# A recurrent layer's chunks go from 16 to 32 tokens, and their triangular inverses from TensorE to VectorE

### What is the reference?

```python
def rwkv_pool_mixer(h, w_in, mu, ...):
    y = h @ w_in                                  # 528 x 1024 @ 1024 x 2304
    ...
    r, k, v, wd, ad, gd = jnp.split(ys, RWKV_SPLITS, axis=-1)
    wlog = -jax.nn.softplus(-(w0 + jnp.tanh(wd) @ w_up).astype(f32)) - 0.5
    decay = jnp.exp(-jnp.exp(wlog))
    a = jax.nn.sigmoid((a0 + ad @ a_up).astype(f32))
    ...
    o = rwkv7_scan(rf, dec, kf, vf, kk, a_h)
    ...
    z = jnp.einsum('blgc,gcd->blgd', d, pool_w.astype(f32))   # d: four window means over time
    return jnp.concatenate([o, z], axis=-1) @ w_out

def rwkv7_scan(r, decay, k, v, kk, a):
    def step(S, inp):
        r_t, w_t, k_t, v_t, kk_t, a_t = inp
        sa = jnp.einsum('bhvk,bhk->bhv', S, -kk_t)
        S = (S * w_t[:, :, None, :]
             + sa[..., None] * (kk_t * a_t)[:, :, None, :]
             + v_t[..., None] * k_t[:, :, None, :])
        o = jnp.einsum('bhvk,bhk->bhv', S, r_t)
        return S, o
    ...
    _, o = lax.scan(step, S0, xs)
```

### Which lines change?

Chunks have 32 tokens (the first one the 16 meta tokens), 17 in all. The products whose triangles are inverted are formed ahead of the loop by `grams_pe`, all heads and chunks, into `grams`. Eight DMAs write them to DRAM in rows of 32 numbers, and another brings them back as `Np`, one 32 x 32 matrix of one head and chunk in each of 128 partitions. `invert` solves all 128 at once on VectorE by 31 outer products, each a multiply and an add; the 8 matrices of the meta chunk are done by GpSimd. The inverses go back over DRAM into `Tc`, in rows of 32 numbers, and `blocks_of` spreads a chunk's into block form `Tb`. The loop itself keeps one product with `Tb`. Both DMA trips stand on SyncE's queue between weight slabs. The window means move into the loop, the cumulated decay becomes a scan, and the `dense_pe` calls go. In the diff below most removed lines are left out.

```diff
-CH = 16
-NCH = T0 // CH
-PAIRS = 4
+CH = 32
+NCH = 1 + SEQ // CH
...
-EV_ORDER = [12, 13] + list(range(4, 8)) + list(range(4)) + list(range(14, 18)) + list(range(8, 12))
+EV_ORDER = [12, 13] + list(range(4, 8)) + list(range(4)) + list(range(8, 12)) + list(range(14, 18))
+EV_EXTRA = (0, 0, 4, 4, 1, 1, 1, 1, 1, 1, 2, 2, 1, 1, 1, 1, 0, 0)
...
+        grams = gr_c(NCH, 2, CH)
+        Np = gr_c(CH, CH)
+        Tc = grams
...
+        Rp = inv_c(CH, CH)
...
+            def grams_pe(u):
+                b = acc_open(L, cnt)
+                for k in range(8 * u, 8 * u + 8 + u):
+                    t0, _ = span((k + 1) % NCH)
+                    at = (k % 8) * 2 * CH
+                    for e in range(2):
+                        for q in range(4):
+                            m, rows = 2 * e + q // 2, slice(64 * (q % 2), 64 * (q % 2) + 64)
+                            mm = pe.matmul(ps[CH * q:CH * q + CH, b + k // 16, at + e * CH:at + (e + 1) * CH],
+                                           X[2][rows, m, t0:t0 + CH], KA[rows, m, t0:t0 + CH], start=True, stop=True)
+                L.put(mm, "acc_full")
...
+                if p in (10, 11):
+                    pe.wait_ge(sem("elem"), 1)
+                    grams_pe(p - 10)
...
-            acc_drain(L, cnt)
-            st_drain(L, cnt)
-            dense_pe(L, 14)
-
-            for c in range(NCH + 1):
...
+            def chunk_grams(c):
+                r, t0 = c % 2, span(c)[0]
+                pe.wait_ge(sem("bke"), c + 1)
+                if c:
+                    pe.wait_ge(sem("gm"), c)
+                for p in range(4):
+                    mm = pe.matmul(ps[:, 6, p * 64:(p + 1) * 64].rearrange("p (a t) -> p a t", a=2), BKe[:, r, p, :],
+                                   both(p, t0), start=True, stop=True)
+                L.put(mm, "pm")
+            def chunk_turns(c):
+                r, t0 = c % 2, span(c)[0]
+                if c:
+                    pe.wait_ge(sem("bt"), c)
+                for p in range(4):
+                    mm = pe.transpose(ps[:, 7, p * P:(p + 1) * P], BKe[:, r, p, :], ident)
+                L.put(mm, "pB")
+                if c == 0:
+                    acc_drain(L, cnt)
+                for p in range(4):
+                    mm = pe.transpose(ps[0:CH, 0, p * P:(p + 1) * P], y(8 + p)[:, t0:t0 + CH], ident)
+                L.put(mm, "pV")
+            def chunk_values(c):
+                r = c % 2
+                pe.wait_ge(sem("gm"), c + 1)
+                pe.wait_ge(sem("uv"), 2 * c + 2)
+                for p in range(4):
+                    mm = pe.matmul(ps[64 * (p % 2):64 * (p % 2) + 64, 1, (p // 2) * 64:(p // 2) * 64 + 64],
+                                   G[64:P, r, p, 1, :], UV[64:P, r, p, :], start=p < 2,
+                                   stop=c == 0 and p >= 2)
+                if c == 0:
+                    L.put(mm, "pW")
+            pe.wait_ge(sem("elem"), 3)
+            pe.wait_ge(sem("ecum1"), 3)
+            pe.wait_ge(sem("ys"), 14)
+            chunk_grams(0)
+            chunk_turns(0)
+            chunk_values(0)
...
+            for c in range(NCH):
+                r = c % 2
+                if c:
+                    pe.wait_ge(sem("S"), c)
+                    pe.wait_ge(sem("are"), c + 1)
                     for p in range(4):
+                        mm = pe.matmul(ps[64 * (p % 2):64 * (p % 2) + 64, 1, (p // 2) * 64:(p // 2) * 64 + 64],
+                                       ARe[:, r, p, 64:P], St[:, r, p, :], start=False, stop=p >= 2)
+                    L.put(mm, "pW")
+                if c + 1 < NCH:
+                    chunk_grams(c + 1)
+                pe.wait_ge(sem("wc"), c + 1)
+                pe.wait_ge(sem("are"), c + 1)
+                for e in range(2):
+                    mm = pe.matmul(ps[:, 2, e * 64:(e + 1) * 64], Tb[:, r, e, :], Wc[:, e, :], start=True, stop=True)
+                L.put(mm, "pU")
+                if c + 1 < NCH:
+                    chunk_turns(c + 1)
+                pe.wait_ge(sem("u0"), c + 1)
+                pe.wait_ge(sem("u1"), c + 1)
+                if c + 1 < NCH:
                     for p in range(4):
+                        mm = pe.matmul(ps[:, 3, p * 64:(p + 1) * 64], Bt[:, r, p, :], UV[:, r, p, :],
                                        start=True, stop=True)
                     L.put(mm, "pS")
+                if c:
+                    pe.wait_ge(sem("oT"), 2 * c)
+                for p in range(4):
+                    if c:
+                        pe.matmul(ps[0:64, 4, p * 64:(p + 1) * 64], St[:, r, p, :], ARe[:, r, p, 0:64],
+                                  start=p == 0, stop=False)
+                    mm = pe.matmul(ps[0:64, 4, p * 64:(p + 1) * 64], UV[:, r, p, :], G[:, r, p, 0, :],
+                                   start=c == 0 and p == 0, stop=p == 3)
+                L.put(mm, "pO")
+                if c + 1 < NCH:
+                    chunk_values(c + 1)
+            pe.wait_ge(sem("oT"), 2 * NCH)
...
+                if n == 4:
+                    for u in range(2):
+                        sp.wait_ge(sem("nst"), u + 1)
+                        for i in range(4):
+                            sp.dma_start(by_block(gram_x)[i][:, 16 * u:16 * u + 16 + 2 * u, :],
+                                         grams[CH * i:CH * i + CH, 8 * u:8 * u + 8 + u, :, :]
+                                         .rearrange("s k e t -> s (k e) t")).then_inc(sem("moved"), 16)
+                    sp.wait_ge(sem("moved"), 128)
+                    sp.dma_start(Np, gram_x[0:P, :].rearrange("g (s t) -> g s t", t=CH)).then_inc(sem("moved"), 16)
+                    sp.dma_start(N0[0:8, :, :], gram_x[P:P + 8, :].rearrange("g (s t) -> g s t", t=CH)
+                                 [:, 0:META, 0:META]).then_inc(sem("moved"), 16)
+                if n == 6:
+                    sp.wait_ge(sem("elem"), 4)
+                    sp.dma_start(inv_x[0:P, :].rearrange("g (s t) -> g s t", t=CH), Rp).then_inc(sem("moved"), 16)
+                    sp.wait_ge(sem("inv0"), 1)
+                    sp.dma_start(inv_x[P:P + 8, :].rearrange("g (s t) -> g s t", t=CH)[:, 0:META, :],
+                                 R0[0:8, :, :]).then_inc(sem("moved"), 16)
+                    sp.wait_ge(sem("moved"), 192)
+                    for i in range(4):
+                        sp.dma_start(Tc[CH * i:CH * i + CH, 0:16, :, :].rearrange("s k e t -> s (k e) t"),
+                                     by_block(inv_x)[i][:, 0:32, :]).then_inc(sem("moved"), 16)
+                        sp.dma_start(Tc[CH * i:CH * i + META, 16, :, :],
+                                     by_block(inv_x)[i][0:META, 32:34, :]).then_inc(sem("moved"), 16)
...
+            def turned(c):
+                r = c % 2
+                L.take("pB")
+                L.fin(act.copy(Bt[:, r, :, :], ps[:, 7, :].rearrange("p (a b) -> p a b", a=4)), "bt")
+                L.take("pV")
+                rows = ps[0:CH, 0, :].rearrange("s (p j v) -> s p j v", p=4, j=2)
+                for j in range(2):
+                    L.fin(act.copy(UV[64 + CH * j:64 + CH * j + CH, r, :, :], rows[:, :, j, :]), "uv")
+            turned(0)
+            for c in range(NCH):
+                r, (t0, n) = c % 2, span(c)
+                L.take("pW")
+                L.fin(act.copy(Wc, ps[:, 1, 0:P].rearrange("p (e v) -> p e v", e=2)), "wc")
+                L.take("pU")
+                L.fin(act.copy(UV[0:64, r, :, :].rearrange("s (e o) v -> s e o v", o=2)[:, :, 0, :],
+                               ps[0:64, 2, 0:P].rearrange("p (e v) -> p e v", e=2)), "u0")
+                if c + 1 < NCH:
+                    turned(c + 1)
+                L.take("pO")
+                out_t = ps[0:64, 4, 0:256].rearrange("v (q j t) -> v q j t", j=2, t=CH)
+                for j in range(2):
+                    L.fin(act.copy(X[1][64 * j:64 * j + 64, :, t0:t0 + n], out_t[:, :, j, 0:n]), "oT")
             split_hi(L, cnt)
...
+            def invert(a, b):
+                for i in range(a, b):
+                    n, w = i + 1, CH - 1 - i
+                    t = outer[:, 0:n * w].rearrange("p (s t) -> p s t", t=w)
+                    L.step(tt(t, Rp[:, 0:n, i:i + 1].to_broadcast([P, n, w]),
+                              Np[:, i:i + 1, i + 1:CH].to_broadcast([P, n, w]), ALU.mult))
+                    L.step(tt(Rp[:, 0:n, i + 1:CH], Rp[:, 0:n, i + 1:CH], t, ALU.add))
             for p in range(18):
...
+                    L.step(dve.memset(Rp, 0.0))
+                    L.step(dve.memset(wk[:, 0:CH * CH:CH + 1], 1.0))
+                if p == 12:
+                    dve.wait_ge(sem("moved"), 160)
+                    invert(0, 10)
+                if p == 13:
+                    invert(10, CH - 1)
+                    L.tell("elem")
...
+            def chunk_masks(c):
                 r = c % 2
+                L.take("pm")
+                grams_c = ps[:, 6, 0:256].rearrange("s (p a t) -> s p a t", p=4, a=2)
```

(227 more changed lines are left out.)

209 lines of the change are left out of this document (39 added, 170 removed).

### What does the profiler show before the change?

How to read it: one execution, slowest core, us unless ns; L and a number is a source line. 1 busy time by engine, 2 the same in 40 slices (tenths; PEclk the granted TensorE clock), 3 DMA queues, 4 the chain that set the end, 5 groups by cost and what they waited for, 6 DMA issues and landing times. The chain is left out here.

```text
span 2915.3 us, 44755 instructions
## 1 busy us (share of the span) xinstructions
PE 2611.3 (90%) x17732; PEld 1872.3 (64%) x17732; DVE 1492.3 (51%) x2406; ACT 1102.4 (38%) x2037; POOL 457.1 (16%) x630
## 2 busy tenths in 40 slices
PE   6879998689999889986899999997887999889998
PEld 5658886568888756663654458564565587764445
DVE  4663333566522654454565325945454344568743
ACT  4323333242322333342432223633655245433322
POOL 0272221330012500000500123010524000000000
PEclk9889998789999989985899999999987999999999
DMA  3110000013222111110123231311001123022221
GB/s 141 58 44 2 1 1 1 30 58 116 97 107 80 54 44 44 51 58 0 61 87 116 87 116 59 112 48 42 17 30 58 58 88 145 28 89 104 90 100 69
DMA packets 29392, 189.01 MB, mean 65 GB/s; under 512 B 3136, under 2 KB 5440, under 8 KB 8192
## 3 DMA queue, kind: packets, MB, share of 16 engines
q1 hardware_dynamic: 28672, 184.30, 17.4%
q10 hardware_dynamic: 512, 1.85, 0.2%
HBM read 184.04 MB, written 2.10 MB: 64 GB/s over the span
## 5 line engine op out<-in xcount | busy, mean ns | idle before, releaser
L454 DVE SCALAR_TENSOR_TENSOR wsp<-raw_w,wsp 128x2048 f16<-128x2048 f32 (+2 forms) x180 | 400.5, 2225 | 197.7 <-ACT wsp L434 189.4
L417 PE MATMUL ps<-hn,wsp 128*128 128x512 f16 x1968 | 433.5, 382 | 6.4 <-DVEq L241 5.1
L412 PE MATMUL ps<-hn,wsp 128*128 128x256 f16 (+1 forms) x2976 | 359.9, 285 | 45.2 <-DVEq L241 15.1
L434 ACT ACTIVATE wsp<-raw_w 128x2048 f16<-128x2048 f32 (+2 forms) x180 | 326.8, 1816 | 120.6 <-PE ps L415 48.2
L412 PEld LDWEIGHTS ps<-hn,wsp 128*128 128x128 f16 x2976 | 299.6, 102 | 102.7 <-POOL hn L879 16.4
L417 PE MATMUL ps<-big,wsp 128*128 128x512 f16 (+1 forms) x1740 | 350.6, 364 | 6.3 <-DVEq L241 6.3
L415 PE MATMUL ps<-hn,wsp 128*128 128x264 f16 x2880 | 345.4, 284 | 8.5 <-DVE hn L705 7.3
L417 PEld LDWEIGHTS ps<-hn,wsp 128*128 128x128 f16 x1968 | 193.0, 98 | 236.6 <-issue 5.9
L415 PEld LDWEIGHTS ps<-hn,wsp 128*128 128x128 f16 x2880 | 288.9, 101 | 63.1 <-issue 10.9
L417 PEld LDWEIGHTS ps<-big,wsp 128*128 128x128 f16 x1740 | 173.5, 100 | 173.5 <-issue 21.2
L412 PE MATMUL ps<-big,wsp 128*128 128x256 f16 (+1 forms) x1800 | 208.6, 279 | 6.2 <-DVE big L405 5.0
(11 more groups left out here) (406 smaller groups left out, 3579.0 us busy)
## 6 DMA issues: line engine op xcount, KB each, us to landing
raw_w<-slabs SPq DMA_DIRECT2D x162, 1024.0 KB, 5.3
raw_w<-slabs SPq DMA_DIRECT2D x10, 512.0 KB, 5.3
raw_w<-slabs SPq DMA_DIRECT2D x8, 384.0 KB, 5.1
h<-xin SPq DMA_DIRECT2D x1, 2112.0 KB, 7.6
out<-hn SPq DMA_DIRECT2D x8, 256.0 KB, 2.1
big<-memx ACTq DMA_DIRECT2D x1, 1024.0 KB, 4.8
sml<-small SPq DMA_DIRECT2D x1, 768.0 KB, 10.5
cst<-consts SPq DMA_DIRECT2D x1, 742.0 KB, 8.9
```

Source lines behind the costliest of these rows:

```text
L412: mm = L.eng.matmul(ps[:rows, b, 0:T // 2], lhsT, rhs[:, z, :], start=first, stop=last)
L417: mm = L.eng.matmul(two(ps[:rows, b, 0:T]), lhsT, rhs, start=first, stop=last)
L434: L.fin(L.eng.activation(wsp[:, n % NW, 0, lo:hi], raw_w[:, q % 2, 0:hi - lo], ACT.Copy, scale=WSCALE), "hi")
L454: L.fin(L.eng.scalar_tensor_tensor(wsp[:, n % NW, 1, lo:hi], raw_w[:, q % 2, 0:hi - lo], WSCALE, wsp[:, n % NW, 0, lo:hi], ALU.mult, ALU.s ...
```

### How fast was the old version?

| what | value |
|---|---|
| time, median of 3 (lowest to highest) | 2916.86 us (2915.92 to 2920.57) |
| the profiled execution: time / span | 2917.46 / 2915.3 us |
| busy: PE, VectorE, ScalarE, GpSimd | 90%, 51%, 38%, 16% of the span |
| mean granted TensorE clock | 0.925 |
| weight slabs: 1,024 KB a DMA, issue to landing | 5.3 us (median) |

### What happened to the run time?

Run time went down by 6.2%.

The changed kernel takes 2740.22 us against 2917.72 us, medians of four executions each; the ratio is 0.9377, 95% interval 0.9344 to 0.9409. One execution of the changed kernel was slow, 2958.22 us at a mean granted clock of 0.802 where the other three had 2727.89 to 2741.74 us at 0.911 to 0.918, and the ratio leaves it out.

A forecast was written before the change was run, and what follows sets the result against it. TensorE was taken to bound the recurrence: a loop of 120 us instead of 278, starting 41 us later, gains 117 us. Predicted 2,800 us, 8 times in 10 between 2,770 and 2,845; faster 0.95.

The forecast's parts named there:

- TensorE bounds the loop, and taking the inverse off it shortens a chunk: Recurrence loop: TensorE busy 69.46 of 73 us is the limit; all squares and products of the inverse leave the loop.
- The loop starts at about 250 us, 41 us later than before: Ahead of the loop: small products, DMA trips and inversion form a serial chain delaying its start 41 us, to about 250.
- 117 forecast: Whole kernel: loop ending near 370 us instead of 487, so 117 us gained, work behind the loop unchanged.
- products of all heads and chunks on TensorE: During the projection: TensorE forms 136 small products, some 15 us, an estimate.
- first trip: Between products and inversion: DMA out and back in 128-byte rows, queued among weight slabs, 15 to 30 us.
- inversion: Between the two DMA trips: 62 dependent operations, 15 us by 709 ns for 528 numbers, with fixed parts about 25 us.
- second trip: After the inversion: DMA out and back in 128-byte rows, queued among weight slabs, 15 to 30 us.
- A chunk of 6.7 us: In the loop: a 32-token chunk keeps matmul groups and transposes of about 6.5 us, 6.7 as copy waits lie behind matmuls.
- 120 us for the whole loop: Recurrence loop: seventeen chunks are 114 us, plus perhaps 6 for late GpSimd steps: 120 us instead of 278.
- The forecast's 6 us: In the loop: late GpSimd steps on the four window means add perhaps 6 us.
- The other side: Ahead of the loop: small-row DMA trips and slabs cost more than the 158 us saved, about 2,930 us; slower 0.04.

### Why was the prediction right in direction and short by a third?

**The main cause of the outcome.** The recurrence is bound by TensorE's stream of small fp32 matmuls, and that stream shrank: the loop fell from 281.6 to 109.6 us, 172 of the 177.5 us gained. Both parts of the change do it, the number of chunks more than the inverse. With unread matmuls of the inverse's load put back into the 17 chunks, the loop took 172.9 us: 17 chunks instead of 33, with the new body that goes with them, give 109 us, and the load's leaving 63 us more. Against the 17 chunks without the load and without the window means on GpSimd, which took 83.9 us, the load is worth 89 us, 5.56 a chunk: the lighter loop loses part of that to waits for GpSimd and to the clock. In the other order, the 33 short chunks without the inverse, and with unread matmuls in the waits to keep the clock up, took 239.0 us: at least 43 us for the inverse, at most 129 us for the rest. So the split depends on the order and is a range: in the loops as they ran 43 to 63 us for the inverse, 109 to 129 us for fewer chunks.

**TensorE bounds the loop, and taking the inverse off it shortens a chunk: right.** A chunk went from 8.27 us for 16 tokens to 5.04 us for 32 at full clock, and to 10.60 us with the load put back.

**The loop starts at about 250 us, 41 us later than before: wrong, and this is the step that failed.** It started at 205.25 us, 1.4 us earlier than before, so 42 us that were to be paid weren't. The loop itself was 10 us shorter than forecast, the old one 4 us longer than had been read, and the work behind it 5 us shorter; with the 117 forecast that makes the 178 us between the two profiled spans. The chain itself was foreseen: products, DMA out and back, inversion, DMA out and back is the chain that ends last, without slack. With the inversion done twice VectorE ended it 24.8 us later, and the kernel was 24.4 us slower. What failed is its start and its price:

| term | forecast, us | measured, us |
|---|---|---|
| products of all heads and chunks on TensorE | 15 | 1.93 + 1.42 = 3.4; 12.3 from their start to the last copy, with a projection tile between |
| first trip, last copy at 152.05 to VectorE's first step | 15 to 30 | 7.3 |
| inversion | 25 | 25.1, with 1.5 for two other steps |
| second trip, from the end of the inversion | 15 to 30 | 19.9, with 5.2 behind a weight slab |

With the block form the chain took 205.25 - 139.72 = 65.5 us. The forecast's terms add up to 70 to 100, which for an end at 250 puts its start between 150 and 180 us; that start, 139.72, was never set down. Of the inversion's 25 us, 15 came from one row of 709 ns for 528 numbers; the 10 of fixed parts had no row and fitted by luck. The 15 us for the products and the 15 to 30 for each trip had no row either: the products and the first trip were put too long, and the second lay within its bounds.

And the earlier kernel had a wait of its own at that place, 19.37 us of TensorE, which stood in the rows read beforehand and was not set against the chain. It came from the window means: VectorE waited for GpSimd's last step of them until 195.00 us, then formed the keys that GpSimd spread for the first chunk. The same change moves these means into the loop and so removes this wait. A chain that ends 18 us after the projection therefore costs nothing against it. That is read from the two traces; no run has the means ahead of the new loop.

**A chunk of 6.7 us: too long.** Transposes and groups were added by their busy times, which overlap in the pipeline: four transposes are shown as 0.60 us, and the next group starts 0.44 us after them. The narrow groups were priced by the earlier kernel's, eight instructions in 0.58 us into one half of the output rows. The new ones alternate between the two halves and take 0.38 us for eight, while the new output products, all into one half, take 1.08 us for sixteen. The Trainium skill, "TensorE: Matmul & The Clock Gate", section "Part 3: Packing small matmuls — row/col tiling", says that small matmuls that land in different row or column tiles of the array run at the same time. The trace agrees: eight in 0.38 us against 0.58, and 272 instructions of 64 x 32 in 3.4 us.

**120 us for the whole loop: near the measured 109.6, by luck, as two errors work against each other.** Chunks were cheaper than forecast, but the window means in GpSimd's stream cost some 22 us and not 6: with them left out the loop took 83.9 us, 25.7 less, of which 4 lie at its start and are not theirs. Twice the GpSimd steps hold the next chunk's keys back, by 2.98 and 2.80 us, the granted clock falls behind that, at first from 1.00 to 0.56 on average, and a chunk takes up to 9.2 instead of 5.04 us. The forecast's 6 us fit the two waits alone; it left out the clock.

**The other side, a handover that holds the loop back by more than it saves: didn't come.** The chain is exposed, but TensorE waits only 9.18 us at its end, where the kernel before had waited 19.37 us.

### What carries over to other kernels?

Where a recurrence is bound by the stream of small matmuls, price a longer chunk by the stream per token: here, without the inverse, a chunk of 16 tokens is 56 matmul instructions in the trace and took 7.13 us, 1.5 of them for unread matmuls, and one of 32 tokens is 60 and took 5.04. A serial side chain over DMA is priced from the time its first link can start, and against the wait that already stands at its end; ask too whether the change itself removes that wait. In a loop of small matmuls a wait on a side engine can cost more than its length when the granted clock falls behind it, here some 22 us for two waits of 3, so work with slack is better kept out of the engine that feeds the loop.

### What did the runs show of the hardware that was not expected?

Taking work off TensorE made the earlier kernel slower: with nine matmul groups less per 16-token chunk it took 3002.27 us instead of 2915.54 in the one execution measured, at a granted clock of 0.50 from 13 us into the loop to its end, although TensorE was busy 66 to 67 us of each 73 and none of its recurring waits was longer than 0.59 us. With unread matmuls in three of the waits the clock was 1.00, a chunk took 7.13 instead of 11.1 us, and the kernel 2878.59 us. The Trainium skill, "TensorE: Matmul & The Clock Gate", section "A second HAM failure mode: psum-queue depth-cycling", tells of a kernel whose frequent short idle times between matmul groups made the clock swing between its two levels. These two runs agree in that frequent short waits and the lower clock went together, and the clock was up with the waits filled; but here it did not swing, it stayed at the lower level.

VectorE inverted 128 triangular matrices of 32 x 32, one in each partition, in 25.1 us: 62 operations of 31 to 256 numbers a partition, 0.2 to 0.4 us each, one behind the other.
